# A decoder trunk's scan: wide transposes, one eviction on another engine, another order of VectorE's work

### What is the reference?

```python
def rwkv7_scan(r, decay, k, v, a_, b_, S0):
    def step(S, inp):
        r_t, w_t, k_t, v_t, a_t, b_t = inp
        sa = jnp.einsum('bhij,bhj->bhi', S, a_t)
        S = S * w_t[:, :, None, :] + sa[..., None] * b_t[:, :, None, :] + v_t[..., None] * k_t[:, :, None, :]
        y = jnp.einsum('bhij,bhj->bhi', S, r_t)
        return S, y
...
    y, S = rwkv7_scan(rh, dh, kh, vh, -kk, kk * ah, S0.astype(F32))
...
    bonus = (jnp.sum(rh * kh * W['r_k'][l].astype(F32), axis=-1, keepdims=True) * vh).reshape(Bn, T, A_WIDTH)
    out = (yn + bonus) * g.astype(F32)
```

### What was edited?

The eighth eviction of the first systems to NX goes from VectorE to ScalarE. Where input blocks and output blocks of both heads and both halves were transposed by four instructions of 32 partitions, one instruction now goes over all 128 partitions for the lower diagonal blocks, and two of 32 partitions follow for the upper ones; the corner copies of both heads are one instruction over 128 partitions. After the elimination of f = 0, the masks of chunk 0 and its bonus product come between the output transposes and not behind them; the work for f = 1 is spread over the first eight chunks in another order. TensorE's bonus sums go pair by pair, so that each waits for one pair alone, and its first chunk's transposes and products come in another order.

```diff
@@ ScalarE
-                            if (f, o, h) != (0, 3, 1):
-                                eng.copy(NX[HEAD[h], f, 8 * o:8 * o + 8, :], bank[4 * h + o][HEAD[h], :].rearrange("p (n s) -> p n s", n=8)
-                                         ).then_inc(scalar_steps, e.step(f"X_ev{f}{o}{h}"))
+                            eng.copy(NX[HEAD[h], f, 8 * o:8 * o + 8, :], bank[4 * h + o][HEAD[h], :].rearrange("p (n s) -> p n s", n=8)
+                                     ).then_inc(scalar_steps, e.step(f"X_ev{f}{o}{h}"))
@@ VectorE
-                eng.wait_ge(tensor_steps, e.at("X03"))
-                eng.wait_ge(vector_steps, e.mine())
-                eng.tensor_copy(NX[hi, 0, 24:32, :], bank[7][hi, :].rearrange("p (n s) -> p n s", n=8)).then_inc(vector_steps, e.step("X_ev031"))
-                eng.wait_ge(vector_steps, e.mine())
                 block_rows = lambda h, w: slice(64 * h + 32 * w, 64 * h + 32 * w + 32)
...
-                def blocks_in(f, h, w):
-
-                    r = block_rows(h, w)
+                every = slice(0, 128)
+
+                def blocks_in(f, r, w, name):
+
                     eng.transpose(elim[f][r, :].rearrange("p (s t) -> p s t", s=32),
-                                  NX[r, f, :, 32 * w:32 * w + 32].rearrange("p b s -> p s b")).then_inc(vector_steps, e.step(f"N_in{f}{h}{w}"))
+                                  NX[r, f, :, 32 * w:32 * w + 32].rearrange("p b s -> p s b")).then_inc(vector_steps, e.step(name))
+
+                def blocks_in_low(f):
+
+                    blocks_in(f, every, 1, f"N_low{f}")
+
+                def blocks_in_high(f, h):
+
+                    eng.wait_ge(vector_steps, e.at(f"N_low{f}"))
+                    blocks_in(f, block_rows(h, 0), 0, f"N_high{f}{h}")
...
-                def corner_out(f, h):
-
-                    r = block_rows(h, 0)
-                    eng.transpose(T11[r, f].rearrange("p b s -> p s b"),
-                                  inv[f][r, :].rearrange("p (t s) -> p s t", t=32)).then_inc(vector_steps, e.step(f"T11_out{f}{h}"))
+                def corner_out(f):
+
+                    eng.transpose(T11[:, f].rearrange("p b s -> p s b"),
+                                  inv[f][:, :].rearrange("p (t s) -> p s t", t=32)).then_inc(vector_steps, e.step(f"T11_out{f}"))
...
+                blocks_in_low(0)
                 for h in range(2):
-                    for w in range(2):
-                        blocks_in(0, h, w)
+                    blocks_in_high(0, h)
                 eng.wait_ge(pool_steps, e.at("unit1"))
                 eliminate(0, 0, 31)
                 eng.wait_ge(vector_steps, e.mine())
                 eng.wait_ge(pool_steps, e.at("p_end"))
-                for h in range(2):
-                    blocks_out(0, h, 1)
-                for h in range(2):
-                    corner_out(0, h)
-                for h in range(2):
-                    blocks_out(0, h, 0)
+                blocks_out(0, every, 1, "T_out01")
...
-                FIRST = (0, 0, 5, 9, 12, 15, 19, 22, 27, 31)
+                FIRST = (0, 0, 5, 9, 12, 15, 19, 23, 27, 31)
                 grams(0)
+                corner_out(0)
                 bonus_v(0)
+                for h in range(2):
+                    blocks_out(0, block_rows(h, 0), 0, f"T_out0{h}0")
                 for n in range(NCH):
                     if n == 0:
                         for o in range(4):
                             eng.wait_ge(scalar_steps, e.at(f"X_ev1{o}1"))
-                        blocks_in(1, 0, 0)
-                        blocks_in(1, 0, 1)
-                    elif n < 5:
+                        blocks_in_low(1)
+                    elif n == 1:
+                        blocks_in_high(1, 1)
+                    elif n < 6:
+                        eliminate(1, FIRST[2 * n - 2], FIRST[2 * n - 1])
+                    elif n == 6:
+                        corner_out(1)
+                    elif n == 7:
+                        blocks_out(1, block_rows(0, 0), 0, "T_out100")
+                    if n + 1 < NCH:
+                        grams(n + 1)
+                    if 0 < n < 5:
                         eliminate(1, FIRST[2 * n - 1], FIRST[2 * n])
                     elif n == 5:
                         eng.wait_ge(vector_steps, e.at("gone1_30"))
-                        blocks_out(1, 0, 1)
...
+                        blocks_out(1, every, 1, "T_out11")
+                    elif n == 7:
+                        blocks_out(1, block_rows(1, 0), 0, "T_out110")
...
                     tt(St[1 - n % 2], St[1 - n % 2], bcast(pend[:, :, n], 2, 64), ALU.mult).then_inc(vector_steps, e.step(f"S_new{n}"))
+                    if n == 0:
+                        blocks_in_high(1, 0)
@@ TensorE
-                for m in range(8):
-                    for o in range(4):
-                        eng.wait_ge(vector_steps, e.at(f"rk{o}"))
+                for o in range(4):
+                    eng.wait_ge(vector_steps, e.at(f"rk{o}"))
+                    for m in range(8):
                         last = mm(bank[0][:, 8 * m + 2 * o:8 * m + 2 * o + 2], proj[:, 4 + o, 128 * m:128 * m + 128], hr[:, o, 2 * o:2 * o + 2], start=True, stop=True)
...
                 grams(0)
+                keys(0)
+                values(0)
                 corner(0, 0, 0)
-                keys(0)
                 corner(0, 1, 0)
-                values(0)
+                from_values(0)
                 corner(0, 0, 1)
-                from_values(0)
                 corner(0, 1, 1)
```

More of the change, by code:

```diff
@@ L1218, in eliminate @@
                         pr = prod[f][:, 0:left * done].rearrange("p (t s) -> p t s", t=left)
-                        eng.wait_ge(vector_steps, e.mine() if j > first else e.at(f"N_in{f}11") if j == 0 else e.at(f"gone{f}_{j - 1}"))
+                        eng.wait_ge(vector_steps, e.mine() if j > first else e.at(f"N_high{f}1") if j == 0 else e.at(f"gone{f}_{j - 1}"))
                         tt(pr, bcast(N[:, 32 * j + j + 1:32 * j + 32], 2, done), bcast(W[:, j, 0:done], 1, left), ALU.mult).then_inc(vector_steps, e.step())
@@ L1222, in eliminate, with blocks_out @@
                         tt(W[:, j + 1:32, 0:done], W[:, j + 1:32, 0:done], pr, ALU.add).then_inc(vector_steps, e.step(f"gone{f}_{j}"))
-                def blocks_out(f, h, w):
-                    r = block_rows(h, w)
+                def blocks_out(f, r, w, name):
                     eng.transpose(Tt[r, f, :, :, 32 * w:32 * w + 32].rearrange("p k n t -> p t (k n)"),
-                                  inv[f][r, :].rearrange("p (t s) -> p t s", t=32)).then_inc(vector_steps, e.step(f"T_out{f}{h}{w}"))
-                def corner_out(f, h):
-                    r = block_rows(h, 0)
-                    eng.transpose(T11[r, f].rearrange("p b s -> p s b"),
-                                  inv[f][r, :].rearrange("p (t s) -> p s t", t=32)).then_inc(vector_steps, e.step(f"T11_out{f}{h}"))
+                                  inv[f][r, :].rearrange("p (t s) -> p t s", t=32)).then_inc(vector_steps, e.step(name))
+                def corner_out(f):
+                    eng.transpose(T11[:, f].rearrange("p b s -> p s b"),
+                                  inv[f][:, :].rearrange("p (t s) -> p s t", t=32)).then_inc(vector_steps, e.step(f"T11_out{f}"))
                 for o in range(4):
-                    eng.wait_ge(scalar_steps, e.at(f"X_ev0{o}{int(o < 3)}"))
+                    eng.wait_ge(scalar_steps, e.at(f"X_ev0{o}1"))
+                blocks_in_low(0)
                 for h in range(2):
-                    for w in range(2):
-                        blocks_in(0, h, w)
+                    blocks_in_high(0, h)
                 eng.wait_ge(pool_steps, e.at("unit1"))
@@ L1815, in system @@
                         else:
-                            eng.wait_ge(scalar_steps, e.at("X_ev030"))
-                            eng.wait_ge(vector_steps, e.at("X_ev031"))
+                            eng.wait_ge(scalar_steps, e.at("X_ev031"))
                         for n in range(8 * f, 8 * f + 8):
@@ L1875, in corner @@
                     if w == 0:
-                        eng.wait_ge(vector_steps, e.at(f"T_out{f}{h}1"))
+                        eng.wait_ge(vector_steps, e.at(f"T_out{f}1"))
                         if n:
@@ L1880, in corner @@
                             for o in range(4):
-                                eng.wait_ge(scalar_steps, e.at(f"X_ev{f}{o}{int((f, o) != (0, 3))}"))
+                                eng.wait_ge(scalar_steps, e.at(f"X_ev{f}{o}1"))
                         for o in range(4):
@@ L1885, in corner @@
                     else:
-                        eng.wait_ge(vector_steps, e.at(f"T11_out{f}{h}"))
+                        eng.wait_ge(vector_steps, e.at(f"T11_out{f}"))
                         eng.wait_ge(scalar_steps, e.at(f"z_ev{n}_{h}"))
```

### Where does the old version spend its time?

How to read it: one execution, slowest core, us unless ns; L and a number is a source line. 1 busy time by engine, 2 the same in 40 slices (tenths; PEclk the granted TensorE clock), 3 DMA queues, 4 the chain that set the end, 5 groups by cost and what they waited for, 6 DMA issues and landing times.

```text
span 3165.3 us, 49209 instructions
## 1 busy us (share of the span) xinstructions
PE 2885.1 (91%) x20858; PEld 2722.5 (86%) x20858; DVE 1453.9 (46%) x2517; ACT 830.3 (26%) x1739; POOL 613.3 (19%) x295
## 2 busy tenths in 40 slices
PE   6997766999899999999999967689998999999997
PEld 6996635878899999999999956368798999999997
DVE  5334749775622222222363265697855222223224
ACT  3111642442411111111321035524333111111112
POOL 2320001023321222212123200100341222221123
PEclk9998966999999999999999988679999999999998
DMA  3112000023211111111221020000331111111111
GB/s 123 47 34 67 1 27 7 19 93 102 70 47 41 43 52 47 47 47 47 70 73 47 21 67 1 28 8 28 119 96 47 48 52 43 47 47 47 41 54 54
DMA packets 55881, 158.12 MB, mean 50 GB/s; under 512 B 9200, under 2 KB 23536, under 8 KB 54896
## 3 DMA queue, kind: packets, MB, share of 16 engines
q1 hardware_dynamic: 52496, 150.76, 15.1%
q0 software_dynamic: 3168, 4.23, 0.5%
HBM read 137.43 MB, written 17.54 MB: 49 GB/s over the span
## 4 chain that ended last, share of the span: by engine, by line
PE 77%; DVE 15%; ACT 4%; issue 3%; DMA 1%; SPq 0%; DVEq 0%; POOL 0%; ACTq 0%
PE bank L1606 21%; PE bank L1608 21%; PE bank L1607 21%; PE bank L1976 1%; PE bank L1972 1%; DVE a_stats L1097 1%; PE bank L1867 1%; PE bank L1952 1%; PE bank L1962 1%; PE bank L1833 1%; PE bank L1775 1%; DVE n_square_sum L1443 1%; DVE act_low L1455 1%; DVE c_T L1222 1%; DVE c_NT L1220 1%
## 5 line engine op out<-in xcount | busy, mean ns | idle before, releaser
L1606 PE MATMUL bank<-act_high,w_high 128*128 128x344 f32 x3504 | 1134.7, 324 | 42.5 <-POOL w_low L493 24.3
L1608 PE MATMUL bank<-act_high,w_low 128*128 128x344 f32 x3504 | 1126.2, 321 | 0.0
L1607 PE MATMUL bank<-act_low,w_high 128*128 128x344 f32 x3504 | 1125.8, 321 | 0.0
L493 POOL TENSOR_TENSOR w_low<-w_raw,w_high 128x1024 fp32r<-128x1024 f32 x206 | 529.6, 2577 | 1670.0 <-ACT w_high L583 1665.8
L1606 PEld LDWEIGHTS bank<-act_high,w_high 128*128 128x128 f32 x3504 | 665.5, 190 | 48.1 <-POOL w_low L493 24.8
L1607 PEld LDWEIGHTS bank<-act_low,w_high 128*128 128x128 f32 x3504 | 664.3, 190 | 2.5 <-issue 1.9
L1608 PEld LDWEIGHTS bank<-act_high,w_low 128*128 128x128 f32 x3504 | 665.2, 190 | 0.0
L1465 DVE TENSOR_TENSOR f_mid<-f_silu,bank 128x344 f32<-128x344 f32 x132 | 67.7, 513 | 851.3 <-PE bank L1608 851.3
L1566 DVE TENSOR_TENSOR resid<-bank,resid 128x344 f32<-128x344 f32 x528 | 270.4, 516 | 209.8 <-PE bank L1608 209.8
L583 ACT CAST w_high<-w_raw 128x1024 fp32r<-128x1024 f32 x206 | 213.1, 1045 | 504.6 <-PE bank L1608 500.4
L1606 PE MATMUL bank<-f_mid_high,w_high 128*128 128x344 f32 x1056 | 341.3, 323 | 4.1 <-DVE resid L1566 4.0
(11 more groups left out here) (287 smaller groups left out, 2942.1 us busy)
## 6 DMA issues: line engine op xcount, KB each, us to landing
w_raw<-wts SPq DMA_DIRECT2D x206, 512.0 KB, 3.7
resid<-x SPq DMA_DIRECT2D x4, 1376.0 KB, 10.2
att_keep<-act_low SPq DMA_DIRECT2D x2, 2064.0 KB, 6.6
act_low<-att_keep POOLq DMA_DIRECT2D x6, 688.0 KB, 6.0
x_keep<-resid SPq DMA_DIRECT2D x3, 1376.0 KB, 6.3
o_y<-resid SPq DMA_DIRECT2D x3, 1376.0 KB, 5.7
resid<-x SPq DMA_DIRECT2D x4, 516.0 KB, 7.7
resid<-x_keep SPq DMA_DIRECT2D x4, 516.0 KB, 6.6
```

The source lines that it names most:

```text
L493: eng.tensor_tensor(wl[s][:, :], raw[s][:, :], wh[s][:, :].bitcast(F32), ALU.subtract).then_inc(w_low, 1)
L1606: mm(out, wh[s][:, wcols], act_h, start=start, stop=False)
L1607: mm(out, wh[s][:, wcols], act_l, start=False, stop=False)
L1608: return mm(out, wl[s][:, wcols], act_h, start=False, stop=stop)
```

### How long did it take before?

| | before |
|---|---|
| median of three runs | 3167.29 us (3165.85 to 3167.81) |
| profiled execution, its own time | 3167.29 us |
| its span | 3165.3 us |
| TensorE matmul busy | 2885.1 us (91%) |
| VectorE busy | 1453.9 us (46%) |
| ScalarE busy | 830.3 us (26%) |
| GpSimd busy | 613.3 us (19%) |
| chain that ended last | TensorE 77%, VectorE 15%, ScalarE 4% |

### What did the forecast say?

VectorE was taken to set the time where the change acts. Per layer 2.6 + 9 - 1 = 10.6 us, 21 us for two layers, gave 3146 us, range 3141 to 3153.

### Did it help?

About level: a run takes 0.21% less time than it did.

The changed kernel takes 3160.73 us (median of 18 runs, 3159.68 to 3162.73) against 3167.69 us for the kernel before on the same chips (18 runs as well). One run of the kernel before took 4919.67 us; the ratio, over the fast runs, is 0.9979 with a 95% interval of 0.9972 to 0.9986. That is 7 us faster, where 21 us were forecast.

What follows compares the result with a forecast made beforehand.

Steps and rivals of the forecast that it cites:

- the 10.6 us forecast per layer: Gain per layer around the elimination and chunk 0: 2.6 + 9 - 1 us; 21 us for two layers.
- TensorE's clock may return later relative to the chunks: TensorE idles before the first transpose lands, so its clock may return later; 1 us allowed as a loss.
- The removed copy and one input transpose: Straight ahead of the elimination on VectorE: 0.69 and 1.94 us saved, so it ends about 2.6 us sooner.
- From the first output transpose to chunk 0's product: Elimination's end to chunk 0's products with the inverse: 19.3 us before, VectorE needs 9.8 after; gain 8 to 9.5 us.
- the 1 to 2 us by which TensorE was to trail: Value products, corners and next grams run on TensorE beside VectorE's transposes and may trail by 1 to 2 us.
- The later chunks: VectorE has slack there, 47.00 of 63.00 us busy with TensorE full; three saved transposes bring next to nothing.
- A transpose of 1024 elements a row over 128 partitions costs here what one over 32 does: VectorE's input and output transposes: unchanged row length of 1024 means unchanged cost, 1.94 us each.
- the way to a slower kernel that was named: Wide transposes cost by partitions, 7.75 us each; elimination starts 3 us later, about 3180 us in total; slower 0.03.
- The bonus work and the gate products: Bonus products and gates on TensorE move ahead, off the path; no gain or loss was put on them.

### Why was the prediction wrong on the size?

The forecast was 3146 us; the change gave 3160.73 us, 7 us less than the 3167.69 us of the kernel before.

**The main cause is TensorE's clock.** The recurrence is a scan through 16 chunks of 64 tokens in each layer. The change brings the first chunk 12.7 us forward in layer 1 (its product with the inverse of its triangular system starts at 542.15 instead of 554.86 us), but TensorE runs that chunk and the first part of the next at the lower of its two levels, a granted clock of 0.50. From chunk 0's product to chunk 1's it takes 14.78 us after and 8.82 us before, so 6.0 us are given back at once; another 0.5 us go in the step behind it (9.59 us instead of 9.07), and 2.4 us go at the end of the scan, where the clock falls to 0.50 in the last chunk. What is left in layer 1, measured at the first VectorE product behind the scan (700.76 before, 696.75 after), is 4.0 us, of which 0.55 lie ahead of the change; over both layers the span is 7.6 us shorter. When only 12 products per layer, whose results are overwritten, were added to the changed kernel to keep TensorE occupied ahead of chunk 0, the clock stayed at 1.00, the step took 9.46 us, and the kernel took 3145.03 us. From one and the same VectorE product ahead of the change to the first one behind the scan, layer 1 takes 214.7 us before, 211.2 after, and 201.5 with the 12 products: 9.7 of the 13.2 us go to the clock. That 3145.03 us lies so close to the forecast of 3146 us is in part luck: the scan gained more than the 10.6 us forecast per layer, and the stretch from layer 1's scan to layer 2's took 2.9 us longer than before.

**The step that failed** is the sentence that TensorE's clock may return later relative to the chunks, with 1 us allowed per layer. The mechanism was named and mis-sized: 6.0 us at the first chunk, 0.5 at the second and 2.4 at the last, 8.9 together, stand where 1 was put. In the kernel before, the lower clock lay mostly under TensorE's wait for VectorE (TensorE was busy 1.90 of the 8 us from 542 to 550, at 0.50); with VectorE out of the way it lay on the path. The trace of before showed 0.72 for the 13 us from 536 to 549, and it should have been asked what chunk 0 costs at 0.50: about 15 us instead of 9.

The Trainium skill, "TensorE: Matmul & The Clock Gate", Part 1 under "What's actually happening", says that the default state of TensorE's clock is the throttled one and that activity releases it. The traces agree as to the fall in idle time: in the changed kernel the granted clock was 0.68, then 0.50, while no product ran from 526 to 534 us. As to the release they agree in part: the clock did come back, but only after 19.7 us in which TensorE was busy for 19.6. They also show a fall without an idle stretch of that length: with 10 products added ahead of chunk 0 the clock fell near 539 us, and TensorE's longest wait between these products and the fall was 0.97 us.

**What held.**
- The removed copy and one input transpose: forecast 2.6 us; the output transposes begin 3.38 us sooner, of which 0.55 lie ahead of the change (the same VectorE product starts at 486.00 before and 485.45 after), so 2.8.
- From the first output transpose to chunk 0's product: forecast 8 to 9.5 us; it fell from 19.29 to 9.96 us, by 9.3. The working behind it was loose: 9.5 us less the 1 to 2 us by which TensorE was to trail is 7.5 to 8.5, and 9 was put. TensorE trailed VectorE's last output transpose by 0.65 us only (541.50 to 542.15).
- The later chunks were to gain next to nothing: from chunk 2 to the last chunk it took 120.18 us before and 120.16 after.
- A transpose of 1024 elements a row over 128 partitions costs here what one over 32 does. The groups by form of the kernel after (count, busy us, mean ns):

```profile
L1231 DVE STREAM_TRANSPOSE c_Tt<-c_T 32x1024 f32<-32x1024 f32 x8 | 15.3, 1917 | 0.1
...
L1206 DVE STREAM_TRANSPOSE c_N<-c_NX 128x1024 f32<-128x1024 f32 x4 | 7.7, 1920 | 0.1
```

Their means differ by 3 ns: the way to a slower kernel that was named, a price by partitions, did not come about. The Trainium skill, "Vector Engine (DVE) Microarchitecture Reference", section 3.8, has a 32 x 32 array in front of each bank of 32 channels, which sustains a rate per lane; the trace agrees, with 1917 ns over 32 partitions and 1920 over 128.

**What was wrong besides.** The bonus work and the gate products, which move ahead on TensorE, were called off the path. With the two parts that move them as the only edit (the eighth copy of the systems to NX, the eviction, on ScalarE instead of VectorE, and the bonus sums pair by pair), the kernel before became 20 us slower, 3187.51 us: TensorE then waits 12.49 us ahead of the corner products, its part of the inverse, and the clock stays at 0.50 until the second chunk. Without these two parts the changed kernel took 3167.68 us; with the sums alone put back, 3159.42 us, no different. So the eviction matters beside the transposes, and the order of the sums by itself does not: with both put back chunk 0 begins at 547.46, with the sums alone at 543.57 us. The copy took 0.69 us on VectorE, but in the kernel before TensorE stood idle for 9.65 us until it was done:

```profile
504.46 1.98 PE L1820 MATMUL bank<-bk_heads,ar_heads 64*64 64x64 f32 x32 [9.65 <-DVE c_NX L1203]
```

**What the runs ruled out.** VectorE's new order did not slow the first chunks: with the 12 products per layer chunk 0 began at 541.65 us, no later than in the changed kernel, and in the same order the step to chunk 1 took 9.46 us. My first reading, that the 9.4 us of idle time ahead of the first output transpose cost the clock, fell too. With 10 products that fill this time the kernel took 3160.16 us, and the clock fell near 539 us, among the short waits behind the transpose. It took two more products there, of 0.70 and 1.13 us, to hold it.

**What stays open.** Whether those two products suffice without the 10 ahead of them was not tried. Why the clock falls at the end of the scan in some kernels and not in others is not shown. Why the clock came back with chunk 0 in the kernel before and one chunk later in the changed one is not explained either. The kernel before with only the two TensorE-side parts has the same products ahead of chunk 0 and also got it back a chunk later.

### What carries over to other kernels?

When a chain on another engine ahead of TensorE is shortened, ask at which clock TensorE will meet the work that arrives earlier, and price the first stretch at the lower level too: here 14.8 us instead of 8.8 for one chunk. A gain that stops short, with the same instructions taking about 1.7 times as long, is read from the granted clock before any dependence is blamed. Where a sparse stretch costs the clock, a little throwaway work in its gaps can be worth far more than its time: here 1.8 us per layer, on top of a filled gap, gave 15 us.

### What was not expected of the hardware?

- The clock stayed at 0.50 for some 20 us of work without a gap: TensorE was busy 19.62 of 19.70 us from 538.2 to 557.9 us in the changed kernel, all of it at 0.50. In the kernel with 22 added products per layer a fall lasted about 3.4 us only, from 547.6 to 551.0 us (mean 0.95 from 544 to 548, 0.62 from 548 to 552, then 1.00), with TensorE busy throughout.
- In five kernels (the changed one, that with 10 added products, those with the eviction and the sums or the sums alone put back, and the kernel before with these two parts) the step from chunk 0 to chunk 1 at 0.50 was 14.78 us to the hundredth, wherever it began, in both layers.
- Whether the clock fell in the last chunk of the scan was not settled by the timing of the chunks before it. The last state products of layer 1 took 1.57 us in the changed kernel, 1.48 with the sums put back, and 0.98 before and in all three kernels with added products. The kernel with the sums put back and the one with 22 added products begin chunk 2 (568.07), chunk 3 (576.71) and the last state products (689.48) at the same time to the hundredth, and only in the first did the clock fall.
